# Hybrid SSD and attention layer on eight cores: order of SyncE's transposes, PSUM pair of the first convolution unit, and GpSimd as issuer of three stores

**Trace summary.** One profiled execution on the slowest core, in us unless ns is written; L12 is line 12 of the kernel. 1 busy time (PEld: TensorE's weight loads), 2 busy tenths in 40 slices (PEclk: granted clock), 3 DMA queues, 4 the chain that ended last, 5 costly groups with the idle time before them and its releaser, 6 DMA issues.

```text
span 1761.4 us, 53243 instructions; the slowest of 8 cores (1746.6 to 1761.4 us)
## 1 busy us (share of the span) xinstructions
PE 1493.1 (85%) x15728; PEld 1014.5 (58%) x15728; DVE 1224.2 (70%) x2959; ACT 1171.6 (67%) x2634; POOL 663.7 (38%) x839
## 2 busy tenths in 40 slices
PE   1699889898888888888888885699999999999995
PEld 0577677776667666666766763344444444444442
DVE  2476755467677676677666766587888788888883
ACT  5576666467777777777776765366666666666663
POOL 2010100012222222212221213367777777777774
PEclk9899999999999999899999996899999999999997
DMA  8799994248789789888777779866767677667863
GB/s 228 226 209 276 281 273 114 58 95 183 180 180 184 175 179 177 171 173 160 167 165 158 173 157 251 248 155 162 183 182 175 161 184 186 170 175 175 187 159 94
DMA packets 488916, 316.62 MB, mean 180 GB/s; under 512 B 417696, under 2 KB 424192, under 8 KB 487936
## 3 DMA queue, kind: packets, MB, share of 16 engines
q1 hardware_dynamic: 488640, 313.22, 75.5%
HBM read 139.60 MB, written 72.88 MB: 121 GB/s over the span
## 4 chain that ended last, share of the span: by engine, by line
PE 47%; SPq 14%; issue 10%; DMA 10%; DVE 9%; ACT 8%; POOL 1%; DVEq 1%; ACTq 0%; POOLq 0%
PE PJ L584 17%; PE PJ L1579 8%; PE PJ L1597 6%; DMA pT<-P 4%; SPq L471 4%; PE QP L1638 3%; PE QP L741 3%; DVE Lt L1787 2%; SPq L542 2%; ACT P L925 2%; PE PX L763 2%; DMA xf<-x 2%; DVE LG L1175 1%; SPq L490 1%; PE QP L1625 1%
## 5 line engine op out<-in xcount | busy, mean ns | idle before, releaser
L584 PE MATMUL PJ<-hT,w_sb 128*128 128x256 bf16 x4128 | 517.4, 282 | 23.3 <-DVE xpad L1057 8.6
L584 PEld LDWEIGHTS PJ<-hT,w_sb 128*128 128x128 bf16 x4128 | 410.2, 101 | 99.6 <-issue 33.1
L1175 DVE CUSTOM_DVE_ANT_0 LG<-QP,biasQ_sb,nsk 128x384 f32<-128x384 f32 (+1 forms) x512 | 288.8, 608 | 113.2 <-PE QP L741 97.5
L925 ACT ACTIVATE P<-LG,nm 128x384 bf16<-128x384 f32 (+1 forms) x512 | 306.2, 599 | 85.7 <-DVE nm L1175 45.1
L1597 PE MATMUL PJ<-wo,catT 128*128 128x512 bf16 x1024 | 245.4, 383 | 6.0 <-DMA catT<-catbf 5.9
L1579 PE MATMUL PJ<-wzg,hTc 128*128 128x512 bf16 x1024 | 244.7, 382 | 2.1 <-DMA hTc<-hTs 2.1
L1787 DVE SCALAR_TENSOR_TENSOR Lt<-QP,CBm 128x512 bf16<-128x512 f32 x256 | 175.7, 686 | 60.3 <-ACT QP L1698 52.2
L1597 PEld LDWEIGHTS PJ<-wo,catT 128*128 128x128 bf16 x1024 | 99.1, 98 | 120.2 <-issue 12.9
L1579 PEld LDWEIGHTS PJ<-wzg,hTc 128*128 128x128 bf16 x1024 | 98.0, 98 | 117.7 <-issue 13.0
L1698 ACT ACTIVATE QP<-QP 128x512 f32<-128x512 f32 x256 | 148.8, 582 | 18.3 <-PE QP L1638 18.3
L1311 POOL TENSOR_TENSOR sn<-nm,cf 128x8 f32<-128x8 f32 x64 | 12.8, 200 | 323.9 <-DVE nm L1175 323.9
(11 more groups left out here) (164 smaller groups left out, 3015.4 us busy)
## 6 DMA issues: line engine op xcount, KB each, us to landing
xf<-x SPq DMA_DIRECT2D x64, 512.0 KB, 5.2
xr<-x SPq DMA_DIRECT2D x32, 512.0 KB, 5.6
out<-fin SPq DMA_DIRECT2D x32, 512.0 KB, 3.4
os<-ob SPq DMA_DIRECT2D x31, 512.0 KB, 3.5
oc<-os SPq DMA_DIRECT2D x31, 512.0 KB, 5.4
stg<-w_in SPq DMA_DIRECT2D x24, 512.0 KB, 6.2
xbcs<-xbcT SPq DMA_DIRECT2D x32, 384.0 KB, 4.6
xbc<-xbcs SPq DMA_DIRECT2D x32, 384.0 KB, 4.4
```

Of the source, the lines that this page charges most:

```text
L584: m = pe.matmul(out[:, c * 256:(c + 1) * 256].rearrange("p (a b) -> p a b", a=2), w_sb[:, kc, col + c * 128:col + (c + 1) * 128], hT[t % 3 ...
L925: ac.activation(P4[g % 3][:, (q % 2) * 2 + par, c0:384], LG[q % 4][:, par, c0:384], AF.Exp, scale=-1.0, bias=nm[m % 2][:, h:h + 1], accum_ ...
L1175: dv.tensor_tensor_reduce(out=LG[q % 4][:, par, c0:384], in0=QK[2 * (q % 2) + par][:, c0:384], in1=biasQ[:, h, c0:384], scale=-1.0, scalar ...
```

**Starting point.**

| what | value |
| --- | --- |
| time, median of 3 runs | 1794.96 us (1760.77, 1794.96, 1852.54) |
| profiled execution | 1762.54 us, span 1761.4 us on its slowest core (1746.6 to 1761.4) |
| busy share of the span | PE 85%, DVE 70%, ACT 67%, POOL 38%, DMA queue 1 75.5% |
| 0 to 300 us (far steps) | PE 221.36, DVE 172.64, ACT 190.10, POOL 36.16 us busy, DMA share 0.89 |
| 300 to 1060 us (near steps) | PE 638.53, DVE 516.23, ACT 541.33, POOL 159.25 us busy, granted clock 0.95, DMA share 0.77 |
| 1060 to 1761 us (forward walk) | PE 633.24, DVE 535.34, ACT 440.16, POOL 468.32 us busy, DMA share 0.71 |

**Task.**

```python
D_MODEL, BATCH, SEQ, CHUNK, WINDOW, BLK = 1024, 4, 8192, 128, 128, 128

def hybrid_layer(x, norm_in_g, w_in, conv_w, conv_b, dt_bias, a_log, d_skip,
                 ssd_norm_g, rel_bias, sink, attn_norm_g, w_out):
    h = rms_norm(x, norm_in_g)
    proj = jnp.einsum('bsd,de->bse', h, w_in)                 # 1024 -> 5152
    z, xbc, dt_raw, q, k, v, ga = jnp.split(proj, PROJ_SPLITS, axis=-1)
    xbc = lax.conv_general_dilated(xbc, conv_w...)            # depthwise, 5 taps, both sides
    xbc = jax.nn.silu(xbc + conv_b)
    xs, Bm, Cm = jnp.split(xbc, [1024, 1280], axis=-1)
    y_fwd = ssd_chunked(xh, dt_f, A_f, Bm, Cm)                # states scanned over chunks of 128
    y_bwd = rev(ssd_chunked(rev(xh), rev(dt_b), A_b, rev(Bm), rev(Cm)))
    y = y_fwd + y_bwd + d_skip * xh
    y_ssd = rms_norm(y * silu(z), ssd_norm_g)                 # by group
    o = windowed_gqa(qh, kh, vh, rel_bias, sink)              # 128 queries see 384 keys
    y_attn = rms_norm(o * silu(ga), attn_norm_g)
    return x + jnp.einsum('bse,ed->bsd', concat([y_ssd, y_attn]), w_out)
# the output is rms_norm(hybrid_layer(...), final_norm_g)
```

**Modification.** Six things change in the near steps, and nothing in what is computed. SyncE no longer issues the stores of the convolved tiles (xbc_d), of the normed tiles (hT_d) and of the states (S_d); GpSimd issues them, at slots 0, 2 and behind each state scaling. SyncE's two hT transposes move from the end of the step (slot 13) to slots 10 and 12. The loads of x move behind the Bt transposes. Wt's transpose moves from slot 1 to 3, its store from 7 to 9. The six convolution units use the PSUM pairs 1, 3, 0, 3, 0, 3 in place of 0, 3, 0, 3, 0, 3, pair 0 being the two projection banks, 1 the first two score banks, 3 the pair PX, and the four score units among them come one convolution unit later. P times V of two units carried from the step before moves from slots 3 and 4 to 4 and 5.

```diff
--- before.py
+++ after.py
@@ -296,7 +296,7 @@
         if 1 <= t <= NS:
             for b in corder(t - 1):
                 ORD[t - 1, "c%d" % b] = len(ORD)
-                ws = (1, 2, 0) if t < NF - 1 else (0, 3)
+                ws = (1, 2, 0) if t < NF - 1 else (1, 3, 0, 3, 0, 3)
                 w = ws[corder(t - 1).index(b) % len(ws)]
                 CV[t - 1, "c%d" % b] = w, sum(v[0] == w for v in CV.values())
 
@@ -362,7 +362,7 @@
         return out + [n * m + k for k, at in (last if t == NS else now).items() if at == s]
 
     def pvslot(t, s):
-        return listed(t, s, 8, {4: 0, 5: 1, 6: 3, 7: 4}, {0: 7, 1: 8, 2: 10, 3: 11},
+        return listed(t, s, 8, {4: 0, 5: 1, 6: 4, 7: 5}, {0: 7, 1: 8, 2: 10, 3: 11},
                       {0: 8, 1: 10, 2: 12, 3: 14, 4: 16, 5: 17, 6: 18, 7: 19})
 
     def ptslot(t, s):
@@ -488,13 +488,6 @@
             sp.wait_ge(*freed(c, "c4"))
             sp.wait_ge(s_st, nst(c))
             sp.dma_start_transpose(out=Bt[u][:], in_=flat(xbcT[c % 2][:, u, 8:10, :])).then_inc(s_Bt[u], 16)
-
-    def sp_xst(c):
-        for n in lastc(c):
-            sp.wait_ge(*freed(c, n))
-        sp.wait_ge(s_xst, 32 * (c - NF))
-        for u in range(2):
-            sp.dma_start(out=xbc_d[tile_of(c, u)], in_=flat(xbcT[c % 2][:, u])).then_inc(s_xst, 16)
 
     def sp_backward():
         sp.dma_start(out=cf[:], in_=cf_d).then_inc(s_cf, 16)
@@ -514,23 +507,15 @@
         sp.dma_start(out=cvb[:], in_=cvb_d).then_inc(s_cvb, 16)
         sp.dma_start(out=biasQ[:].rearrange("p a b -> p (a b)"), in_=bq_d).then_inc(s_bq, 16)
         for t in range(NS + 1):
-            c = t - 2
-            if c >= 0 and own(c):
-                sp_xst(c)
-            if t < NS and own(t):
-                sp.wait_ge(s_hst, 32 * (t - NF))
-                for u in range(2):
-                    sp.wait_ge(s_hT[u], 16 * (t + 1))
-                    sp.dma_start(out=hT_d[tile_of(t, u)], in_=flat(hT[t % 3][:, u])).then_inc(s_hst, 16)
             for k in list(wrange(t))[:6]:
                 sp_weight(k)
             for s in range(nslots(t) + 1):
                 J = t - 1 - NF
-                if 0 <= J < NF and s == 1:
+                if 0 <= J < NF and s == 3:
                     sp.wait_ge(s_wp, 4 * (J + 1))
                     sp.wait_ge(s_cst, 16 * J)
                     sp.dma_start_transpose(out=Wt[:], in_=flat(Wp[:])).then_inc(s_wT, 16)
-                if 0 <= J < NF and s == 7:
+                if 0 <= J < NF and s == 9:
                     i0 = tile_of(t - 1, 0)
                     sp.wait_ge(s_wT, 16 * (J + 1))
                     sp.dma_start(out=cs_d[i0:i0 + 2].rearrange("u p d s -> p u d s"),
@@ -544,20 +529,13 @@
                     i = NTH - 1 - m
                     sp.wait_ge(s_o, 2 * (m + 1))
                     sp.dma_start(out=o_d[i], in_=flat(ob[m % 2][:])).then_inc(s_od[m % 2], 16)
-                for cc, s0 in owned(t):
-                    if s - s0 in (3, 6):
-                        u = 1 if s - s0 == 3 else 0
-                        n = 2 * (cc - NF) + 1 - u
-                        sp.wait_ge(s_Sc, n + 1)
-                        sp.dma_start(out=S_d[tile_of(cc, u)], in_=Sbf[n % 2][:]).then_inc(s_Sd[n % 2], 16)
-                if s == (6 if t < NF - 1 else 13) and t + 2 < NS:
+                if s == (6 if t < NF - 1 else 10) and t + 2 < NS:
                     sp_hT(t + 2, 0)
+                if s == (6 if t < NF - 1 else 12) and t + 2 < NS:
                     sp_hT(t + 2, 1)
-                if s == (7 if t < NF - 1 else 13) and t + 3 < NS:
+                if t < NF - 1 and s == 7:
                     sp_x(t + 3)
                 if t == NS:
-                    if s == 2:
-                        sp_xst(NS - 1)
                     if s == 7:
                         sp_Bt(NS - 1)
                     sp_early(10 + s)
@@ -571,6 +549,8 @@
                     sp_wstore(k)
             if 1 <= t < NS:
                 sp_Bt(t - 1)
+            if t >= NF - 1 and t + 3 < NS:
+                sp_x(t + 3)
             if t == NS - 1:
                 for n in range(10):
                     sp_early(n)
@@ -625,7 +605,10 @@
             for s, n in punits(c + 1)[-2:]:
                 pe.wait_ge(*freed(c + 1, n))
         elif w == 1:
-            pe.wait_ge(s_XX, max(0, 2 * c))
+            if c + 1 < NS:
+                pe.wait_ge(s_XX, max(0, 2 * c))
+            if att(c + 1):
+                pe.wait_ge(s_nm, 2 * (16 * (c - NF) + (11 if c + 1 < NS else -1)))
         elif w == 2:
             pe.wait_ge(s_Sa, max(0, nst(c - 1) + 2 if c >= 1 else 0))
         else:
@@ -723,8 +706,10 @@
         t = NS - 1 - i // 2
         if q == 0:
             pe.wait_ge(s_Sa, 2 * (NF - 1))
-            for w in (1, 2):
-                pe.wait_ge(s_cf2[w], convs_on(NS - 1, w))
+            pe.wait_ge(s_cf2[2], convs_on(NS - 1, 2))
+        if q % 16 in (0, 12):
+            m = q // 16 + NF + 1
+            pe.wait_ge(s_cf2[1], convs_on(NS - 1 if m == NS else m - 1 if q % 16 == 12 else m - 2, 1))
         if j == 0:
             for tt in near(i):
                 pe.wait_ge(*freed(tt, "k"))
@@ -775,8 +760,8 @@
             qs = qconv(t)
             for k, b in enumerate(corder(t - 1)):
                 pe_conv(t - 1, b)
-                if k in (1, 3):
-                    for q in qs[k - 1:k + 1]:
+                if k in (2, 4):
+                    for q in qs[k - 2:k]:
                         pe_qk(q)
 
     def pe_far_step(t):
@@ -1344,6 +1329,21 @@
         po.wait_ge(s_ex, c + 1)
         po.tensor_tensor(h16(Sst[:]), h16(Sst[:]), bc3(EXp(c)[:, 64 + u * 32 + 16:64 + u * 32 + 32], 64),
                          ALU.mult).then_inc(s_Sm, 1)
+        po.wait_ge(s_Sc, k + 1)
+        po.dma_start(out=S_d[tile_of(c, u)], in_=Sbf[k % 2][:]).then_inc(s_Sd[k % 2], 16)
+
+    def po_xst(c):
+        for n in lastc(c):
+            po.wait_ge(*freed(c, n))
+        po.wait_ge(s_xst, 32 * (c - NF))
+        for u in range(2):
+            po.dma_start(out=xbc_d[tile_of(c, u)], in_=flat(xbcT[c % 2][:, u])).then_inc(s_xst, 16)
+
+    def po_hst(t):
+        po.wait_ge(s_hst, 32 * (t - NF))
+        for u in range(2):
+            po.wait_ge(s_hT[u], 16 * (t + 1))
+            po.dma_start(out=hT_d[tile_of(t, u)], in_=flat(hT[t % 3][:, u])).then_inc(s_hst, 16)
 
     def po_rs(t):
         po.wait_ge(s_var, t + 1)
@@ -1381,6 +1381,12 @@
                 for cc, s0 in owned(t):
                     if s - s0 in (1, 5):
                         po_S(cc, 1 if s - s0 == 1 else 0)
+                if s == 0 and own(t - 2):
+                    po_xst(t - 2)
+                if s == 2 and own(t) and t < NS:
+                    po_hst(t)
+                if s == 2 and t == NS:
+                    po_xst(NS - 1)
                 if s == 8 and t + 2 < NS:
                     po_rs(t + 2)
                 if s == 9 and 1 <= t < NS:
```

**Effect.** The edit saved 3.6% of the run time.

The changed kernel took 1698.29 us, median of 4 runs (1697.02 to 1701.54); the kernel before, beside it on the chip, 1778.95 us (1760.77 to 1852.54). The ratio, from which executions slowed by over 1.5% (1852.54 and 1794.96 us here) are left out, is 0.9642, 95% interval 0.9615 to 0.9669: 3.6% faster, some 63 us. The profiled execution's span is 1700.4 us on its slowest core against 1761.4 us.

A forecast was written before the change was run, and what follows sets the result against it. It took SyncE's serial DMA issues at each near step's end to hold up TensorE. Gains of 20 (Bt), 25 (pT), 15 (slow matmuls) and 5 us (convolution), 65 us, less 9 us, from 1762.5 us gave 1706 us, range 1670 to 1750.

The forecast's parts named there:

- the stores: Near step's end: four stores, with hT and x, among about 11 us of issues taken out of SyncE's way.
- the convolution: Convolution units in the near steps: little gain, 5 us, since ScalarE enters its SiLUs only after its last exponentials.
- 25 us from P: Near step's end: P's transpose goes as soon as its exponentials are ready, used one slot later; 25 us of 39.8.
- 20 us from B: Near step's end: B's transposes issued some 5 us sooner, which should end TensorE's 22.7 us wait; 20 us gained.
- 15 us from projection groups: After the Bt wait: one projection group a step takes 3.49 instead of 1.91 us, some 24 us lost; 15 counted.
- the 11 us of issues: Near step's end: hT, x and four stores leave SyncE's way, about 11 us, so Bt is issued some 5 us sooner.
- the forecast's slow end: Near steps: GpSimd's issues take several us each, TensorE waits 3 us more a step; about 1805 us, chance 0.07.
- the allowance: Near steps: 9 us taken back by crowded DMA engines, less ScalarE slack and six GpSimd issues a step.

**Why the prediction was right.**

The forecast was 1706 us (1670 to 1750), faster by over 2% at 0.74, on the ground that SyncE's serial issues at the end of each near step held TensorE up. Measured were 1698.29 us, a ratio of 0.9642 (0.9615 to 0.9669). The ground was right. Two of the parts named as gains, the stores and the convolution, brought none, and that the sum came out near is in part luck, as shown below.

**Main cause.** The order of SyncE's issues made the kernel faster, above all the two transposes of the normed input, which left the end of the near step, where they stood ahead of the transposes that TensorE waits for, for slots 10 and 12. With SyncE's order alone changed, and no other part of the change but P times V of two units one slot later, the ratio was 0.9628 (0.9604 to 0.9653). With those two transposes alone moved it was 0.9722 (0.9699 to 0.9745), 49 us; with the rest of the order alone 0.9938 (0.9920 to 0.9957), 11 us. The stores on GpSimd alone gave 0.9998 (0.9969 to 1.0026), the PSUM pair of the first convolution unit alone 1.0006 (0.9989 to 1.0022).

**Where the time came from.** The stretch of score matmuls shrank from 725.9 to 661.4 us. Without the last near step, TensorE waited 39.8 us for the transposes of P (the attention's exponentials) and 22.7 us for those of B (convolved columns that the state product needs) before; 4.6 us and none after. The prediction said 25 us from P and 20 us from B. P gave more, 35 us. B gave its 22.7 us, but 8.6 us came back as a wait for VectorE's scaled X (3.2 us before, 11.8 us after), the other operand of the same state product.

The three waits follow one another at the step's end, and in the runs one grew where another was cut. So look at their sum. It was 65.7 us before and 16.4 us after; 62.2 us with the stores alone, which gained nothing, 53.1 us with the rest of the order alone, which gained 11 us though its wait for B was gone, and 24.8 us with the transposes of the normed input alone, which gained 49 us. With the PSUM pair alone it was 54.4 us and nothing was gained, as TensorE was busy 9 us longer.

**The clock.** The prediction took 15 us from projection groups (16 matmuls) that ran at 3.49 us instead of 1.91 us after the wait for B. It had read one such group and counted one in each of fifteen steps, 24 us. The profiled core shows 13 in eleven steps, of 2.88 to 3.62 us, together 20.6 us above 1.91 us each; in the changed kernel none takes over 2.3 us. TensorE's busy time in the near steps fell by 18.6 us (579.70 to 561.07), and the granted clock over them rose from 0.95 to 0.99 of full speed. Before, right behind a wait of 3.05 us for B, five microseconds look like this (stretch, length, PE, PEld, DVE, ACT, POOL busy us, granted clock, DMA share, GB/s):

```profile
645.00:650.00 5.00, 3.81 (x19) 2.35 (x16) 2.55 (x7) 0.60 (x1) 0.00 (x0) 0.66 1.19 298
```

A mean of 0.66 between the levels of 1.2 and 2.4 GHz says that most of those five were at the lower one. The Trainium skill, "TensorE: Matmul & The Clock Gate", section "HAM oscillation — how this bites in real kernels", describes this form of loss, DMA waits after which matmuls start at the low clock; the 3.49 us group behind the wait for B agrees with that.

With the wait gone, the group takes 1.91 us. The slow clock isn't gone altogether. In three near steps of the changed kernel a score unit among the convolution units is slow, in two of them right behind its new wait for the first SiLU. In one the granted clock is 0.66 over 611 to 616 us, and four matmuls take 1.44 us that take 0.82 us in the same step at 615.28 us:

```profile
611.49 1.44 PE L726 MATMUL QP<-KTz,QT 128*128 128x384 bf16 x4 [2.11 <-ACT xbcT L897]
```

**The stores: the step that failed.** The prediction counted four stores among the 11 us of issues whose leaving brings the gain. The 11 us don't come out of the trace that it read: in that step the two transposes of the normed input with the loads of x took 4.3 us and the four stores 3.0 us, 7.3 us in all, and 8.4 us in the next step. And the stores' leaving brought nothing. By themselves on GpSimd they shortened the wait for P from 39.8 to 11.2 us and lengthened that for B from 22.7 to 48.3 us, as the B transposes, now with the stores of the convolved tiles issued beside them instead of behind them, took 6.9 us to land instead of 4.8. And with SyncE's order changed the stores may stay with SyncE: in one step they are through 1.4 us before the transpose of P is issued, in the next 0.15 us, and without the last near step TensorE waits 4.6 us for P, as in the whole change. So the sum of issue times wasn't the measure of the gain; what counts is what stands ahead of B and, once the exponentials are ready, ahead of P.

**The convolution.** 5 us were counted for the other PSUM pair. Alone it gave none (at most 2 us by its interval); beside the rest of the change, the ratio with it was 0.9642 and without it 0.9658 (0.9630 to 0.9687), intervals that overlap. The waits of convolution units for the eviction of the last q (16.0 us) and for earlier SiLUs (21.3 us) became a wait of one score unit for the first SiLU (31.6 us). ScalarE begins its SiLUs behind its last exponentials in both kernels; another pair of banks for TensorE doesn't bring that forward.

**What was taken back.** 9 us were allowed for DMA load, ScalarE and GpSimd. GpSimd is 53.2 us busier (663.7 to 716.9) over 96 issues, 0.55 us each, not the several us of the forecast's slow end, and the DMA share of the near steps went from 0.81 to 0.90, with P's transposes landing in a median of 4.4 us instead of 3.8. What the stores and the pair cost doesn't show in the ratio: without them it is 0.9628, with them 0.9642, and the intervals overlap. The forecast missed by 8 us. P and the clock were counted low by 14 us in all, B and the convolution high by 11 us, which nearly cancel: that is the luck in the number. They leave 3 of the 8 us. The other 5 are the allowance: the measured terms add up to 68 us where 64 us were gained, so about 4 us were taken back and not 9.

**Left open.** Whether the early transposes of the normed input help through SyncE's freed 3 us of issue or through their transfers no longer standing ahead of B on the DMA engines was not separated by a run. The landing times speak for the issue: with these transposes alone moved, those of B took a median of 5.5 us from issue to landing, not less than the 4.9 us before (both 300 to 1000 us). Which of the loads of x, the transpose and store of the packed sums (Wt) and the later slot of P times V made the remaining 11 us wasn't run. The loads do bear on B's landing: its median was 3.1 us with them behind B and the normed input's transposes still ahead of it.

**What to carry to other kernels.**

Where one engine issues all DMAs, list what stands ahead of each transpose that TensorE waits for, and move from there first what isn't needed for long: here two transposes used two steps later were worth 49 us. Giving stores to another engine takes them out of the program order, not off the DMA engines; alone it only moved the wait from one transpose to the other. Add up the waits that follow one another: one that goes can come back at the next. A bank change doesn't help a unit whose consumer is late: look at when the engine that frees the bank gets to it.

**What the runs showed that was not expected.**

- The stores on GpSimd run as a queue of their own, `q0 software_dynamic`, 5.0% of the 16 engines' time for 29.37 MB. A store of 256 KB (the states) landed in a median of 4.2 us against 2.9 us when SyncE issued it, and that of the convolved tiles in 4.5 us against 4.9 us, but in 7.0 us with the stores alone on GpSimd, where it ran beside the transposes of B.
- A shorter issue chain with the same transfers made the DMA engines fuller, not the transfers fewer: the share rose from 0.81 to 0.94 in the near steps with SyncE's order alone changed, and the kernel was as fast as the whole change.
